# An encoder layer in passes of 512 tokens, the mixing placed between feed-forward products

**Profile.** The page is one execution under the profiler, slowest core; times in us unless marked ns, Lnnn a source line. Parts: engine busy times, 40 slices in busy tenths (PEclk is TensorE's granted clock), DMA queues, the critical chain, the costliest instruction groups (busy, mean ns, idle before and its releaser), DMA issues.

```text
span 2715.7 us, 36835 instructions; the slowest of 8 cores (2704.9 to 2715.7 us)
## 1 busy us (share of the span) xinstructions
PE 2391.7 (88%) x11845; PEld 1100.0 (41%) x12076; DVE 1021.7 (38%) x1635; ACT 781.0 (29%) x1536; POOL 207.9 (8%) x250
## 2 busy tenths in 40 slices
PE   4999888899779988899968998879996999888997
PEld 2444344344334434344423443434442444333443
DVE  3323355233323335523352333653234223552333
ACT  3101266111521026611151112661115111662103
POOL 0000000000300000000030000000003000000003
PEclk9999999999889999999988999999997999999999
DMA  5656300444554330044555433004454554004433
GB/s 136 84 85 102 61 1 1 70 70 72 121 113 76 59 59 1 1 70 70 83 132 96 70 62 55 1 1 70 75 89 132 87 96 74 1 1 70 70 59 89
DMA packets 61297, 181.23 MB, mean 67 GB/s; under 512 B 5056, under 2 KB 5184, under 8 KB 61120
## 3 DMA queue, kind: packets, MB, share of 16 engines
q0 software_dynamic: 51040, 144.23, 33.2%
q1 hardware_dynamic: 10080, 34.62, 4.0%
HBM read 306.27 MB, written 16.78 MB: 119 GB/s over the span
## 4 chain that ended last, share of the span: by engine, by line
PE 75%; issue 7%; ACT 6%; DMA 5%; DVE 5%; POOL 1%; SPq 0%; DVEq 0%; ACTq 0%; another core or an unknown queue 0%; POOLq 0%
PE ps L357 44%; PE ps L369 21%; PE ps L452 5%; DMA out<-H 3%; PE ps L380 2%; PE pst L344 1%; DMA H<-x 1%; DVE JUNK L565 1%; ACT HID L529 1%; ACT RDEN L535 1%; DMA WGU<-wgu 1%; DVE HID L582 1%; DVE XNT L572 1%; PE ps L399 1%; DVE MIXT L632 1%
## 5 line engine op out<-in xcount | busy, mean ns | idle before, releaser
L357 PE MATMUL ps<-XNT,WGU 128*128 128x512 bf16 (+2 forms) x5869 | 1233.6, 370 | 13.9 <-DMA WGU<-wgu 4.7
L357 PEld LDWEIGHTS ps<-XNT,WGU 128*128 128x128 bf16 x5984 | 575.7, 99 | 667.8 <-issue 32.6
L369 PE MATMUL ps<-WD,HID 128*128 128x512 bf16 x2753 | 624.2, 380 | 55.9 <-DVE HID L582 34.8
L503 ACT ACTIVATE SG<-ps 128x512 bf16<-128x512 f32 x374 | 214.0, 572 | 1491.1 <-PE ps L357 1488.1
L582 DVE TENSOR_TENSOR HID<-ps,SG 128x512 bf16<-128x512 f32 x374 | 246.9, 660 | 991.0 <-PE ps L357 965.3
L596 DVE SCALAR_TENSOR_TENSOR H<-ps,H 128x512 f32<-128x512 f32 x512 | 352.8, 691 | 301.0 <-PE ps L369 288.0
L369 PEld LDWEIGHTS ps<-WD,HID 128*128 128x128 bf16 x2816 | 258.0, 97 | 420.3 <-issue 186.1
L660 POOL DMA_DIRECT2D WGU<-wgu x176 | 93.8, 533 | 1913.4 <-PE ps L357 1900.8
L344 PE MATMUL pst<-IDB,XN 128*128 128x128 bf16 x768 | 73.1, 252 | 159.6 <-DVE XNT L572 100.0
L452 PE MATMUL ps<-WOUT,MIXT 128*128 128x512 bf16 x497 | 125.6, 406 | 41.8 <-DVE MIXT L632 41.1
L380 PE MATMUL ps<-WIN,XNTB 128*128 128x512 bf16 (+1 forms) x762 | 145.2, 346 | 9.7 <-DVE XNTB L572 9.4
(11 more groups left out here) (66 smaller groups left out, 871.4 us busy)
## 6 DMA issues: line engine op xcount, KB each, us to landing
WGU<-wgu POOLq DMA_DIRECT2D x176, 512.0 KB, 5.4
WD<-wd POOLq DMA_DIRECT2D x16, 1536.0 KB, 15.4
WD<-wd POOLq DMA_DIRECT2D x16, 1280.0 KB, 12.0
H<-x SPq DMA_DIRECT2D x32, 512.0 KB, 4.4
out<-H SPq DMA_DIRECT2D x32, 512.0 KB, 5.0
WIN<-win POOLq DMA_DIRECT2D x1, 2560.0 KB, 31.6
WOUT<-wout POOLq DMA_DIRECT2D x1, 2048.0 KB, 26.0
BPOOL<-bpool POOLq DMA_DIRECT2D x1, 640.0 KB, 17.7
```

The lines of the kernel that those rows point to most:

```text
L357: ins = pe.matmul(out=bank(key)[:, 0:nn], lhsT=wv[:, h, k, :], rhs=XNT[:, k, o:o + nn], start=(k == 0), stop=(k == 7))
L369: ins = pe.matmul(out=bank(key)[:], lhsT=HID[:, ci, li * 128:(li + 1) * 128], rhs=WD[:, ci, nh * 512:(nh + 1) * 512], start=(ci == 0), sto ...
L503: act.activation(out=SG[:, pair % 2, 0:nn], in_=bank(key)[:, 0:nn], func=AF.Silu).then_inc(free[use[key][0]], 1)
```

**Timings so far.**

- time, median of 3 runs: 2722.16 us (2717.44 to 2907.76)
- profiled execution: its time: 2717.22 us
- profiled execution: span of its slowest core: 2715.7 us
- TensorE matmul busy: 2391.7 us (88%)
- VectorE busy: 1021.7 us (38%)
- ScalarE busy: 781.0 us (29%)
- GpSimd busy: 207.9 us (8%)
- granted TensorE clock, mean by core: 0.960 to 0.963
- read from device memory by the core: 306.27 MB

**Task.**

```python
def reference(x, ...):                      # x: (8, 4096, 1024) float32, one layer
    h = x
    h = h + 0.5 * swiglu(rms_norm(h, g1), w_gate1, w_up1, w_down1)      # 1024 -> 2816 -> 1024
    u = rms_norm(h, gm) @ w_in                                         # 1024 -> 1280
    q, k, v, pc = split(u, [512, 640, 768])                            # 8 query heads, 2 key/value heads of 64
    q, k = rope(q), rope(k)                                            # on the first 16 of 64 dimensions
    a = window_attention(q, k, v, sink)                                # |distance| <= 128, softmax with a sink logit
    p = multiscale_pool(pc, w_pool, pool_scale)                        # centred means of 2/4/8/16, 4 groups of 128
    h = h + concat([a, p]) @ w_out                                     # 1024 -> 1024
    h = h + 0.5 * swiglu(rms_norm(h, g2), w_gate2, w_up2, w_down2)
    return rms_norm(h, g_final)

def swiglu(x, w_gate, w_up, w_down):
    return (silu(x @ w_gate) * (x @ w_up)) @ w_down
```

**Modification.** The passes have 4 tiles instead of 8. Each pass is a first feed-forward of the *next* pass's tiles and a second feed-forward of its own (the first call has 5 tiles, the last first feed-forward 3). The mixing of a pass is cut into slots, and the slots are laid at even distances between the gate, up and down products of the next pass's first feed-forward (for the last pass, of the seventh pass's second feed-forward). The blocks are three (8, 7, 7). Feed-forward products rotate over four PSUM banks, mixing products over three.

SiLU is computed as (1 + tanh(g/2)) * g by ScalarE (tanh) and VectorE, and the factor 0.5 goes into the 0.25 at the down product. The norm's 1/sqrt is a power on GpSimd instead of Ln and Exp on ScalarE, and the softmax denominator gets a reciprocal on VectorE. The score mask is applied by GpSimd after the exponential instead of by a matmul before it; the sink is added by VectorE instead of by a matmul; the pooling's linear layer is multiplied into w_out once at the start (8 products in float32). During the first three calls the bf16 weights are also written to tensors in device memory (some from the buffers on chip, some by a cast from memory to memory), and from then on SyncE's queue loads them from there.

The diff, cut to its core:

```diff
-NT_ALL = 32
+NT = 32
 NCH = 22
-BLOCKS = [list(range(0, 6)), list(range(6, 12)), list(range(12, 17)), list(range(17, 22))]
-NPASS = 4
-TPP = 8
-HS = 10
-NEG = -30000.0
+BLOCKS = [list(range(0, 8)), list(range(8, 15)), list(range(15, 22))]
+LAST = len(BLOCKS) - 1
+HS = 13
+RING = (4, 5, 6)
+TB = 7
 
...
+class Call:
+    def __init__(self, no, n, tiles, buf, rnd):
+        self.no, self.n, self.tiles, self.buf, self.rnd = no, n, tiles, buf, rnd
+        per = 3 if len(tiles) == 5 else len(tiles)
+        self.groups = [(o, tiles[o:o + per]) for o in range(0, len(tiles), per)]
+def feed_forward_calls():
+    first = [list(range(0, 5))] + [list(range(4 * p + 1, min(4 * p + 5, NT))) for p in range(1, 8)]
+    calls = [Call(0, 0, first[0], 0, 0)]
+    for p in range(8):
+        if p < 7:
+            calls.append(Call(len(calls), 0, first[p + 1], 1, p + 1))
+        calls.append(Call(len(calls), 1, list(range(4 * p, 4 * p + 4)), 0 if p < 7 else 1, p))
+    return calls
+def from_scratch(n, rnd, c):
+    return rnd >= 2 or (c % 2 == (0 if n == 0 else 1) if (rnd == 1 and n == 0) or (rnd == 0 and n == 1) else rnd == 1)
+def to_scratch(n, rnd, c):
+    if n == 0:
+        return (rnd == 0 and c % 2 == 0) or (rnd == 1 and c % 2 == 1)
+    return rnd == 0 and c % 2 == 0
...
+    def mix_slots(p, buf):
+
+        slots = []
+        tiles = list(range(4 * p, 4 * p + 4))
+
+        def proj(t):
+            return [[("xs", t, 1)], [("nt", t, 1)], [], [("wq", t)], [("wp", t)], [("wk", t)], [], [], [("qkt", t)]]
+
+        for t in ([0, 1] if p == 0 else [4 * p + 1]):
+            slots.append([("sq", t, 1)])
+            slots += proj(t)
+        if 4 * p + 2 < NT:
+            slots[-1].append(("sq", 4 * p + 2, 1))
+        for i in tiles + [None]:
+            o = None if i == tiles[0] else (tiles[-1] if i is None else i - 1)
+            t = i + 2 if i is not None and i + 2 <= min(4 * p + 4, NT - 1) else None
+            L = [[] for _ in range(14)]
+            if i is not None:
+                nb = len(around(i))
+                L[0] += [("sc", i, 0)]
+                L[2] += [("sc", i, 1)]
+                if nb == 3:
+                    L[4] += [("sc", i, 2)]
+                L[9] += [("pv", i, 0)]
+                L[10] += [("pv", i, 1)]
+                L[12] += [("rc", i, 0), ("pd", i), ("rc", i, 1)]
+                L[13] += [("rc", i, 2), ("rc", i, 3)]
+            if t is not None:
+                L[0] += [("xs", t, 1)]
+                L[1] += [("nt", t, 1)]
+                L[3] += [("wq", t)]
+                L[6] += [("wp", t)]
+                L[11] += [("wk", t)]
+                L[13] += [("qkt", t)]
+                if t + 1 <= min(4 * p + 4, NT - 1):
+                    L[13] += [("sq", t + 1, 1)]
+            if o is not None:
+                L[0].insert(0, ("nm", o))
+                L[5] += [("op", o, 0)]
+                L[7] += [("op", o, 1)]
+                L[8] += [("sq", o, 2)]
+                L[10] += [("xs", o, 2)]
+                L[12].insert(0, ("nt", o, 2, buf, o - tiles[0]))
+            if i is None:
+                L = [L[0], [], L[5], L[7], L[8], [], L[10], [], L[12]]
+            slots += L
+        return slots
+
+    def pre_slots(tiles, buf):
+
+        slots = []
+        for li, t in enumerate(tiles):
+            slots += [[("sq", t, 0)], [("xs", t, 0)], [("nt", t, 0, buf, li)]]
+        return slots
...
+    for call in calls:
+        n, tiles = call.n, call.tiles
+        if call.no == 0:
+            slots = [[]] * 12 + [[("fold", g, nh)] for g in range(4) for nh in range(2)] + pre_slots(calls[1].tiles, 1)
+        elif call.n == 0:
+            slots = mix_slots(call.rnd - 1, 0)
+        elif call.rnd == 6:
+            slots = mix_slots(7, 1)
+        elif call.rnd < 6:
+            slots = pre_slots(calls[call.no + 1].tiles, 1)
+        else:
+            slots = []
...
+            spots += [len(chunks)] * (2 * len(tiles))
+        total = sum(spots) - 20
+        at = []
+        acc = 0.0
+        k = 0
+        for w in spots:
+            acc += w
+            m = 0
+            while k + m < len(slots) and (k + m + 0.5) / len(slots) * total <= acc:
+                m += 1
+            at.append(slots[k:k + m])
+            k += m
+        at[-1] = at[-1] + slots[k:]
+        at.reverse()
+
+        def spot():
+            for slot in at.pop():
+                for item in slot:
+                    put(item)
...
+                for gi, (o, gt) in enumerate(call.groups):
+                    ffn_bank(("gate", g, gi))
+                    ffn_bank(("up", g, gi))
+                    u = n_of["unit"]
+                    n_of["unit"] += 1
+                    use["unit", u] = ("gate", g, gi)
+                    steps.append(("gate", g, gi, u, call, ci, o, gt))
+                    spot()
+                    steps.append(("up", g, gi, u, call, ci, o, gt))
+                    use["chunk", g] = use["up", g, gi]
+                    if gi == len(call.groups) - 1:
+                        load_chunk(g + 4)
+                    if ci == 1 and gi == 0:
+                        steps.append(("wd", call, b))
+                    if call.no == 1 and gi == 0:
+                        steps.append(("conv", ch))
+                    spot()
+                    ffn_bank(("down", n, b, t, nh))
+                    steps.append(("down", call, b, li, t, nh, n_of["chunk"] - 1))
+                    spot()
...
+    wgu_s = [dt(f"wgu{n}_bf16", [NCH, 128, 2048], BF16, kind="Internal").ap() for n in (1, 2)]
+    wd_s = [dt(f"wd{n}_bf16", [NCH, 128, D], BF16, kind="Internal").ap() for n in (1, 2)]
...
+                    _, call, b, li, t, nh, g = step
+                    key = ("down", call.n, b, t, nh)
                     nb = len(BLOCKS[b])
+                    gi = 0 if li < len(call.groups[0][1]) else 1
                     if use[key][1]:
                         pe.wait_ge(free[use[key][0]], use[key][1])
                     for ci in range(nb):
+                        if ci in (0, nb - 1):
+                            hk = ("up", g - (1 if ci == 0 else 0), gi)
+                            pe.wait_ge(free[use[hk][0]], done(hk))
                         ins = pe.matmul(out=bank(key)[:], lhsT=HID[:, ci, li * 128:(li + 1) * 128],
                                         rhs=WD[:, ci, nh * 512:(nh + 1) * 512], start=(ci == 0), stop=(ci == nb - 1))
...
-                    _, g, gi, n, ci, o, nn, last_tile, pair = step
                     act.wait_ge(full[use[key][0]], done(key))
-                    act.activation(out=SG[:, pair % 2, 0:nn], in_=bank(key)[:, 0:nn],
-                                   func=AF.Silu).then_inc(free[use[key][0]], 1)
+                    if u >= 2:
+                        before = use["unit", u - 2]
+                        act.wait_ge(free[use[before][0]], done(before))
+                    act.activation(out=TH[:, u % 2, 0:nn], in_=bank(key)[:, 0:nn], func=AF.Tanh,
+                                   scale=0.5).then_inc(s_th, 1)
...
+                    dve.wait_ge(s_th, u + 1)
+                    dve.scalar_tensor_tensor(out=SG[:, u % 2, 0:nn], in0=TH[:, u % 2, 0:nn], scalar=1.0,
+                                             in1=bank(kg)[:, 0:nn], op0=ALU.add,
+                                             op1=ALU.mult).then_inc(free[use[kg][0]], 1)
                     dve.wait_ge(full[use[ku][0]], done(ku))
                     dve.wait_ge(free[use[kg][0]], done(kg))
-                    dve.tensor_tensor(out=HID[:, ci, o:o + nn], in0=bank(ku)[:, 0:nn], in1=SG[:, pair % 2, 0:nn],
-                                      op=ALU.mult).then_inc(free[use[ku][0]], 1)
+                    dve.tensor_tensor(out=HID[:, ci, o * 128:o * 128 + nn], in0=bank(ku)[:, 0:nn],
+                                      in1=SG[:, u % 2, 0:nn], op=ALU.mult).then_inc(free[use[ku][0]], 1)
...
+                elif step[0] == "rc":
+                    _, i, h = step
+                    dve.wait_ge(s_den, 2 * i + 2)
+                    dve.reciprocal(out=RDEN[:, h * 128:(h + 1) * 128],
+                                   in_=RDEN[:, h * 128:(h + 1) * 128]).then_inc(s_rden, 1)
...
+                    if not from_scratch(n, rnd, c):
+                        pool.dma_start(out=WGU[:, g % 4, :], in_=wgu_d[n][c]).then_inc(s_cast[g % 4], 16)
...
+                elif step[0] == "conv":
+                    c = step[1]
+                    pool.dma_start(out=wd_s[1][c], in_=wd_d[1][c]).then_inc(s_conv, 16)
+                    if c % 2:
+                        pool.dma_start(out=wgu_s[1][c], in_=wgu_d[1][c]).then_inc(s_conv, 16)
...
+                elif step[0] == "sq":
+                    no = step[3]
+                    pool.wait_ge(s_sq, no + 1)
+                    pool.tensor_scalar(out=ST[:, no, 1:2], in0=ST[:, no, 0:1], scalar1=1.0 / D, scalar2=1e-6,
+                                       op0=ALU.mult, op1=ALU.add).then_inc(s_ms, 1)
```

(159 more changed lines are left out.)

730 lines of the change are left out of this document (298 added, 432 removed).

**Predicted.** TensorE was taken to bound the kernel: 2,361 us of products, plus 40 us of first-call waits, 40 us of fill and tail, and 40 us of woven waits, make 2,481 us. Predicted: 2,480 us, between 2,400 and 2,570.

**Effect.** Run time went down by 6.3%.

The changed kernel takes 2547.43 us (median of 4 runs, 2544.49 to 2549.94) against 2719.8 us before: a ratio of 0.9371, 95% interval 0.9352 to 0.939. Its slowest core spans 2546.0 us in the profiled execution, against 2715.7 us.

The account below looks back on a forecast made before the run.

Parts of the forecast that it names:

- TensorE bounds the kernel, but not evenly: Whole kernel: TensorE busy 97.22 of 100 us inside a feed-forward, 84.78 in mixing, 65.05 across a pass boundary.
- The products, 2,361 us: TensorE's work: feed-forwards 1,875 us, mixing's full-width products 339 us, transposes and pooling products 147 us.
- 40 us of woven waits: Mixing woven into the feed-forward: waits of its chain, whose engines work in order, about 40 us.
- 0.222 us per product: TensorE's pace for each full-width product, from 451 products in a 100 us feed-forward window; used for feed-forwards and mixing.
- Start and end, 80 us in all: Outside the products and woven waits: some 40 us of first-call waits, and 40 us for fill and the last tile's tail.
- 40 us of waits in the first call: First call, 5 tiles: 141 us of products against about 180 us of weight traffic, so some 40 us are waits.
- 40 us of fill and tail: Start and end of the kernel: fill and the last tile's tail add 40 us.
- its 180 us: First call: casting 16.5 MB of weights and about 4 MB of projection weights, writing 11 MB back, about 180 us.
- The strongest way to the other side: Woven waits cost what separate mixing did and bf16 reads starve the feed-forward: about 2,740 us; chance of slower 0.03.
- VectorE stays near half busy and ScalarE has room: VectorE gains a pass over each gate product but stays near half busy; ScalarE is not near its limit.

**Why the prediction was right, and what was mis-sized in it.**

**The main cause.** The kernel is faster because TensorE no longer stands idle, and no longer slows down, while the mixing and the pass boundaries go on. A steady pass fell from 336.2 us to 290.5 us per 4 tiles, 366 us over the whole sequence:

| per 4 tiles, in the steady passes (us) | time | TensorE idle | TensorE busy | mean clock |
|---|---|---|---|---|
| kernel before | 336.2 | 37.1 | 299.1 | 0.95 |
| changed kernel | 290.5 | 8.8 | 281.8 | 0.99 |
| changed kernel, mixing not woven but reordered to stand alone | 340.1 | 41.8 | 298.3 | 0.92 |

Of the 46 us, 28 are idle time that is gone. The other 17 are products that take less time: some are no longer there, and the rest run at a higher clock. The last row is the direct test. It holds the same products as the changed kernel and every other part of the change, and the gain is gone: 2,987 us in all, 267 us more than the kernel before, of which 31 us lie in the steady passes and the rest in the costlier start and end. With the woven order kept and only the products between taken away, a pass took 354.5 us and the kernel 3,083 us. So in both orders tried the removed mask, sink and pooling products and the bf16 copies bring no gain in the steady passes without the weaving.

That does not make the weaving of the mixing worth all of the 46 us. The mixing of the changed kernel, standing alone, took 110 us for 4 tiles, where the mixing before took 78 us. A kernel with a mixing of 78 us left alone and with the new, overlapped pass boundary would take about 309 us per 4 tiles, an estimate from these figures. It was not tested.

**Where the 46 us per 4 tiles came from.** Before, TensorE had no feed-forward product between a last down product at 732.0 us and the next gate product at 768.0 us, 36 us per 8 tiles, and in a window there was busy 4.04 of 20 us at a clock of 0.50, which is 1.2 GHz. That is 18 us per 4 tiles, most of which the second buffer for normalised tiles removes by letting them be prepared during the second feed-forward; the transposes made in the gap (32 in the 20 us of that window) still have to be made. Mixing took 156.6 us per 8 tiles (1005.0 to 1161.6 us), 78 us per 4. The down products waited 34.8 + 17.1 us in all for hidden columns and for banks, 6.5 us per 4 tiles; after, none waits for either. What is left of the 46 us, some 21 us or a little more, is the mixing itself, and some of it is products that went: mask, sink and pooling weights were 44.3 + 25.0 + 12.7 = 82 us of TensorE's busy time, at most 10 us per 4 tiles. This split is an estimate from the traces; only the weaving as a whole was tested.

**Point by point.**

- That TensorE bounds the kernel, but not evenly, and that filling the gaps brings it to the pace of its feed-forward windows: right. Behind 700 us TensorE waited only 60 us.
- The products, 2,361 us, and 40 us of woven waits, 2,401 us together: too high by 77 us. The steady pace times 8 is 2,324 us, waits included. The mis-sized term is the 0.222 us per product: it divides a window of 100 us by its 451 products, though TensorE was busy for only 97.22 us of it. The busy time alone gives 0.2156 us, which makes the 9,976 full-width products 64 us less; in a 20 us window of gates the kernel before already started 93 products, 0.215 us each. After, half of the 20 us windows looked at between 1225 and 1585 us are busy throughout, and TensorE is busy for 346 of these 360 us. The woven waits, put at 40 us, were 60 us behind 700 us.
- Start and end, 80 us in all (40 us of waits in the first call, 40 us of fill and tail): too low by 142 us, since 222 us were measured. This is the step that failed. It was sized by bytes and by the two queues' mean rates, for the first call alone, and the second and third calls were given no loss. Its own terms do not give its 180 us either: 20.5 MB at 160 GB/s and 11 MB at 320 GB/s are 162 us, or 170 us if its MB are of 1,048,576 bytes, and that would have left only 20 to 30 us of waits. In fact the last product of the first call started at 249.2 us. The second feed-forward call (from its first down-weight load to that of the third) took 251 us, where it takes 182 us without copying, and the third 137 us in place of 121 us. With no copies made, and so no casts in the second and third call either, the kernel took 2,442 us; the copying costs at most 105 us in all.
- More than half of these 105 us is not bandwidth but order. SyncE's list put each store, which waits for a cast, ahead of the load of the next chunk. With the stores two places later and the same bytes the kernel took 2,487 us, 60 us less. The other 45 us go with the traffic: copies, casts from memory to memory and casts to the chip beside the loads of the second call, where the DMA engines are busy 0.9 in several stretches. How they divide was not tested.
- The remaining start and end, 109 us with no copies made, hold 46 us before the first gate product (in the changed kernel's trace), and the casts that feed a first call of only 5 tiles; how they divide was not tested.
- The two errors, -77 and +142 us, nearly cancel: 2,481 + 65 = 2,546 us. That the forecast came out 65 us from the measured time, and inside its range, is luck in so far: it is no good account of the start.
- The strongest way to the other side (woven waits as dear as separate mixing, bf16 reads starving the feed-forward, about 2,740 us, for which no working was given): did not happen. Behind 700 us no wait for a weight is listed. With float32 casts throughout the kernel took 2,611 us, 26 us more per pass, and waited 160 us for weights, 108 of them behind 600 us: the starving was real for casts, not for bf16 reads.
- "VectorE stays near half busy and ScalarE has room": right, 46% and 27%. But a free engine is not a free path: with the one-instruction SiLU back, VectorE had 252 us less work and the kernel was 45 us slower, with 154 table loads of 1.28 us on ScalarE, against 17 in the kernel before, whose exponentials and gates do not alternate. TensorE's waits for scaled tiles and exponentials, both made by ScalarE, rose by 40 us. So tanh pays here because the work is woven; tanh in the kernel before was not tested.

**What to carry to other kernels.**

When a matmul-bound kernel has a latency-bound stage, lay that stage's steps between the products of the next block, and order them by the time of the products between them; the same order without products between can be slower than no weaving at all (354.5 us a pass here, against 336.2 us). Keep functions of different tables out of such a mix even if one instruction becomes two. When one queue both stores what another queue brings and loads what comes next, put each store where its data has surely landed, and sum the DMA work of every call of the start, not of the first alone.

**What the runs showed that was not expected.**

- The clock made the loss of standing alone larger. In the mixing that stood alone, with TensorE 66% busy and idle for up to 4.1 us at a time, the granted clock averaged 0.74, while the kernel before, 17.40 of 20 us busy in its mixing, held 1.00; at the pass boundary it fell to 0.50. The Trainium skill, page "TensorE: Matmul & The Clock Gate", section "What's actually happening", says that the engine's recent activity sets its clock, between the full and the half rate; these rows agree.
- The casts of 512 KB landed after 5.4 us in the median in the kernel before, 12.0 us in the changed kernel and 18.3 us with no copies made, where all 22 of them lie in the first call. So it is not the stores alone that make a cast late: the most likely reason, not tested, is that casts issued close together for a short call stand behind one another.
- With the stores later, one core of each neighbouring pair (0 and 1, 2 and 3, ...) finished near 2,445 us and the other near 2,480 us; the gap of 28 us was there by the second block of the second call (298.7 against 326.9 us on cores 1 and 0). With no copies made the cores lie within 13 us, as in the kernel before (within 11 us). But it is not the copies alone: with every weight cast in every call and nothing copied, one core of each pair still ended 21 to 26 us after the other. What the two cores of a pair contend for was not tested.
